# A ring of eight weight slots for 32 streamed experts, and the place of the tail's gate weights

## What was changed

The ring has eight slots. Piece number q of the stream (six per expert) goes to slot q mod 8, is loaded once piece q - 8 has been read, and TensorE waits on that slot's semaphore. The slots of six pieces repeat after four experts, so SyncE's and TensorE's loops are unrolled over four. The last expert, and any that follow it, use slots 2 to 7 with the rule of six slots. The gate weights go to slots 2 and 3 behind the last expert's pieces: one half when its first two pieces have been read, the other after the read-back of the first token tile. `g_final` is loaded last. VectorE's and ScalarE's loops keep one trip per expert.

```diff
-RING = 6
+RING = 8
 PPI = 6
+GROUP = 4
+LAST = RING - PPI
...
         ring = sb("ring", [P, RING, DC * 512])
-        early = sb("early", [P, 2, DC * 512])
...
-        wple = early[:, :, :].rearrange("p b n -> p (b n)").rearrange("p (c n) -> p c n", c=DC)
+        wple = ring[:, 2:4, :].rearrange("p b n -> p (b n)").rearrange("p (c n) -> p c n", c=DC)
...
-            for s in range(2):
-                load(1, s, early, ahead)
-            for s in range(2):
-                wait_used(FIRST, s)
-                load(2, s)
-            for s in range(2, PPI):
-                wait_used(FIRST, s)
-                load(1, s)
+            for q in range(RING, GROUP * PPI):
+                sp.wait_ge(piece_used, q - RING + 1)
+                load(q // PPI, q % PPI, slot_of(q))
             sp.wait_ge(items_ok, 1)
...
-            def load_around(i, between=None):
-
-                e = loaded(item(i, 1))
-                for s in range(2, PPI):
-                    if s == 4 and between is not None:
-                        sp.dma_start(wple[:, between * 4:between * 4 + 4, :],
-                                     w_gate_rows[:, between * 4:between * 4 + 4, :]).then_inc(tail_in[0], 16)
-                    wait_used(i, s)
-                    load(e, s)
-                e = loaded(item(i, 2))
-                for s in range(2):
-                    wait_used(item(i, 1), s)
-                    load(e, s)
...
+            def load_all(ld):
+                e = loaded(ld)
+                for s in range(PPI):
+                    sp.wait_ge(piece_used, lin(ld, PPI, s + 1 - RING))
+                    load(e, s, slot_of(ld[1] * PPI + s))
+
+            with sp.Fori(1, NE // GROUP - 1) as j:
+                for d in range(GROUP):
+                    load_all((j, d, GROUP))
+            for c in range(NE - GROUP, NE - 1):
+                load_all(at(c))
             nl = sp.value_load(cnti[0:1, 0:1], min_val=NE - 1, max_val=NE + EXTRA - 1)
-            with sp.Fori(NE - 2, nl) as j:
-                e = loaded((j, 1))
+            with sp.Fori(NE - 1, nl + 1) as j:
+                e = loaded((j, 0, 1))
                 for s in range(PPI):
-                    wait_used((j, 0), s)
-                    load(e, s)
-            wait_used((nl, 0), 0)
+                    sp.wait_ge(piece_used, lin((j, 0, 1), PPI, s + 1 - PPI))
+                    load(e, s, s + LAST)
+            sp.wait_ge(piece_used, PPI * (NE - 1))
...
+            sp.wait_ge(piece_used, nl * PPI + 2)
+            gate_weights(0)
+            sp.wait_ge(y_dma, nl * 16 + (16 * ND + 16))
+            rows_back(0)
+            gate_weights(1)
+            for t in range(1, NT):
+                rows_back(t)
+            sp.dma_start(gfin, A["g_final"].rearrange("(a n) -> a n", a=1).to_broadcast([P, D])).then_inc(tail_in[3], 16)
...
-            trip(SECOND)
-            with pe.Fori(1, DOUBLES[0] - 1) as j:
-                trip((j, 1))
+            for c in range(1, DOUBLES[0]):
+                trip(at(c))
             double(0)
-            with pe.Fori(DOUBLES[0], DOUBLES[1] - 1) as j:
-                trip((j, 2), (j, 1))
+            trip(at(DOUBLES[0] + 2), at(DOUBLES[0] + 1))
+            with pe.Fori(2, DOUBLES[1] // GROUP) as j:
+                for d in range(GROUP):
+                    trip((j, d + 1, GROUP), (j, d, GROUP))
+            for c in range(DOUBLES[1] // GROUP * GROUP, DOUBLES[1]):
+                trip(at(c + 1), at(c))
             double(1)
```

More of the change, by code:

```diff
@@ L118, in build, with piece4 @@
         area = sb("area", [P, 9216])
+        def piece4(slot):
+            return ring[:, slot, :].rearrange("p (c n) -> p c n", c=QC)
         def piece(slot):
@@ L127, in build @@
         vnew = [ring[:, 5, x * 1536:(x + 1) * 1536].rearrange("p (t n) -> p t n", t=3) for x in range(2)]
-        vcache = [early[:, 0, x * 2048:(x + 1) * 2048].rearrange("p (t n) -> p t n", t=4) for x in range(2)]
-        relb = early[:, 1, 0:4 * BW].rearrange("p (h n) -> p h n", h=4)
+        vcache = [ring[:, 6, x * 2048:(x + 1) * 2048].rearrange("p (t n) -> p t n", t=4) for x in range(2)]
+        relb = ring[:, 7, 0:4 * BW].rearrange("p (h n) -> p h n", h=4)
         o = 4 * BW
-        upto = early[:, 1, o:o + 576]
+        upto = ring[:, 7, o:o + 576]
         o += 576
-        causal = early[:, 1, o:o + BW]
+        causal = ring[:, 7, o:o + BW]
         o += BW
-        dlam = early[:, 1, o:o + 256]
+        dlam = ring[:, 7, o:o + 256]
         S = ring[:, 1, 0:4 * SW].rearrange("p (b n) -> p b n", b=4)
@@ L183, in build @@
         loadf = cut(COLS)
-        assert a <= 9216
+        assert a <= 9216 and all(d % GROUP == GROUP - 2 for d in DOUBLES)
         ident = sb("ident", [P, P])
@@ L236, in build @@
         pT = ring[:, 1, 3072:3712].rearrange("p (c n) -> p c n", c=2)
-        tsig = ring[:, 3, 1792:2816]
+        tsig = ring[:, 6, 0:1024]
         Yg = [v.rearrange("p (k n) -> p k n", n=D) for v in (ring[:, 4, :], ring[:, 5, :], area[:, 0:TOPK * D])]
@@ L270, in build @@
         wst = [sem(f"wst{i}") for i in range(RING)]
-        ahead = [sem(f"ahead{i}") for i in range(2)]
         piece_used = sem("piece_used")
@@ L279, in build @@
         pair_ok, need_ok, rank_ps, table_ps = sem("pair_ok"), sem("need_ok"), sem("rank_ps"), sem("table_ps")
-        tail_in = [sem(f"tail_in{i}") for i in range(3)]
+        tail_in = [sem(f"tail_in{i}") for i in range(4)]
         yg = [[sem(f"yg{i}_{k}") for k in range(TOPK)] for i in range(NT)]
@@ L339, in lin, with at, slot_of @@
         def lin(i, m, a=0):
-            reg, c = i
-            return c * m + a if reg is None else reg * m + (c * m + a)
+            reg, c, step = i
+            return c * m + a if reg is None else reg * (step * m) + (c * m + a)
         def item(i, d=0):
-            return (i[0], i[1] + d)
+            return (i[0], i[1] + d, i[2])
+        def at(c):
+            return (None, c, 1)
+        def slot_of(q):
+            return q % RING
         def gate_bank(t):
@@ L351, in ple_bank @@
             return (0, 6, 0)[t]
-        FIRST, SECOND = (None, 0), (None, 1)
+        FIRST = at(0)
         G_BANK, U_BANK, Y_BANK, ROWS_BANK, TOK_BANK, ACT_BANK, TAB_BANK, NUM_BANK = range(8)
@@ L385, in _, with load @@
                 sp.dma_start(vcache[x], A[n].rearrange(RE[n], p=P)).then_inc(vc_in, 16)
-            def load(e, s, into=None, done=None):
+            def load(e, s, slot):
                 src = wexp[s // 2][bass.ds(e, 1), s % 2].rearrange("a p c n -> (a p) c n") if not isinstance(e, int) else wexp[s // 2][e, s % 2]
-                sp.dma_start((ring if into is None else into)[:, s, :].rearrange("p (c n) -> p c n", c=QC), src).then_inc((done or wst)[s], 16)
-            def wait_used(i, s):
-                sp.wait_ge(piece_used, lin(i, PPI, s + 1))
+                sp.dma_start(piece4(slot), src).then_inc(wst[slot], 16)
             def load_logs(h):
@@ L423, in _ @@
             sp.wait_ge(out_dma, OUT_PRE)
-            load(0, 0)
+            load(0, 0, 0)
             sp.wait_ge(mixed_ok, 1)
             sp.wait_ge(o_ps, NO)
-            for s in (1, 2, 5):
-                load(0, s)
+            for q in (1, 2, 5, 6, 7):
+                load(q // PPI, q % PPI, q)
             sp.wait_ge(wo_ps, 2 * NT)
-            for s in (3, 4):
-                load(0, s)
-            for s in range(2):
-                load(1, s, early, ahead)
-            for s in range(2):
-                wait_used(FIRST, s)
-                load(2, s)
-            for s in range(2, PPI):
-                wait_used(FIRST, s)
-                load(1, s)
+            for q in (3, 4):
+                load(0, q, q)
+            for q in range(RING, GROUP * PPI):
+                sp.wait_ge(piece_used, q - RING + 1)
+                load(q // PPI, q % PPI, slot_of(q))
             sp.wait_ge(items_ok, 1)
@@ L478, in _ @@
-            wait_used((nl, 0), 0)
+                    sp.wait_ge(piece_used, lin((j, 0, 1), PPI, s + 1 - PPI))
+                    load(e, s, s + LAST)
+            sp.wait_ge(piece_used, PPI * (NE - 1))
             sp.dma_start(prow[:, 0:2, :], A["p_prompt"][0, 0].rearrange("(t p) n -> p t n", p=P)).then_inc(tail_in[2], 16)
             sp.dma_start(prow[0:DEC, 2, :], A["p_sample"][0, 0]).then_inc(tail_in[2], 16)
-            sp.dma_start(gfin, A["g_final"].rearrange("(a n) -> a n", a=1).to_broadcast([P, D])).then_inc(tail_in[2], 16)
@@ L482, in _, with gate_weights, rows_back @@
             sp.dma_start(wproj, A["w_ple_proj"][0].rearrange("(c p) n -> p c n", p=P)).then_inc(tail_in[1], 16)
-            sp.wait_ge(y_dma, nl * 16 + (16 * ND + 16))
-            for t in range(NT):
+            w_gate_rows = A["w_ple_gate"][0].rearrange("(c p) n -> p c n", p=P)
+            def gate_weights(h):
+                sp.dma_start(wple[:, h * 4:h * 4 + 4, :], w_gate_rows[:, h * 4:h * 4 + 4, :]).then_inc(tail_in[0], 16)
+            def rows_back(t):
                 r = ROWS[t]
```

(66 more changed lines are left out.)

## What the kernel has to compute

```python
def expert(acc, xs):
    wg, bg, wu, bu, wd, bd, c = xs
    g = jnp.minimum(hf @ wg + bg, SWIGLU_LIMIT)
    u = jnp.clip(hf @ wu + bu, -SWIGLU_LIMIT, SWIGLU_LIMIT)
    y = ((u + 1.0) * (g * jax.nn.sigmoid(SWIGLU_ALPHA * g))) @ wd + bd
    return acc + c[:, None].astype(y.dtype) * y, None
...
x = x + _moe(_rmsnorm(x, g_ffn), w_r, b_r, w_gate, b_gate, w_up, b_up, w_down, b_down)
x = x + (p_i @ w_ple_proj) * jax.nn.sigmoid(_rmsnorm(x, g_ple) @ w_ple_gate)
```

## Baseline

| what | before |
|---|---|
| time, median of 3 runs | 1305.39 us (1304.92 to 1306.88) |
| span of the profiled execution (its own) | 1312.3 us |
| TensorE matmul busy | 1208.1 us (92%) |
| VectorE, ScalarE, GpSimd busy | 313.2, 180.3, 75.4 us |
| moved by DMA | 453.84 MB, mean 346 GB/s |
| waits of TensorE for `w_up` and `w_gate` pieces | 46.3 and 5.4 us |
| the longest chain, by engine | TensorE 58%, DMA 38% |
| `early` <- `w_ple_gate` | 2 issues of 2048 KB, 15.7 us to landing |

### Profiler output for the unedited kernel

The page is one execution under the profiler, slowest core; times in us unless marked ns, Lnnn a source line. Parts: engine busy times, 40 slices in busy tenths (PEclk is TensorE's granted clock), DMA queues, the critical chain, the costliest instruction groups (busy, mean ns, idle before and its releaser), DMA issues.

```text
span 1312.3 us, 15798 instructions
## 1 busy us (share of the span) xinstructions
PE 1208.1 (92%) x5925; PEld 503.6 (38%) x5925; DVE 313.2 (24%) x880; ACT 180.3 (14%) x416; POOL 75.4 (6%) x143
## 2 busy tenths in 40 slices
PE   6999997989999999998989899999988889889886
PEld 5656665443333333333333333333333333333332
DVE  2333445352211211111111111212111111111153
ACT  2223333010100001000010000000000000000032
POOL 6000011000000000000000000000000000000000
PEclk9999976979999999999999999999999999999988
DMA  9651145469999999999999999999999999999751
GB/s 292 197 160 32 51 155 202 173 270 382 395 428 428 429 418 377 428 429 428 429 429 428 428 429 428 423 377 429 428 427 430 428 428 428 428 430 427 305 160 40
DMA packets 63956, 453.84 MB, mean 346 GB/s; under 512 B 9104, under 2 KB 26104, under 8 KB 39348
## 3 DMA queue, kind: packets, MB, share of 16 engines
q1 hardware_dynamic: 57728, 442.26, 81.9%
q0 software_dynamic: 4128, 10.78, 2.2%
q10 hardware_dynamic: 2068, 0.37, 0.2%
HBM read 444.16 MB, written 14.47 MB: 349 GB/s over the span
## 4 chain that ended last, share of the span: by engine, by line
PE 58%; DMA 38%; DVE 2%; ACT 1%; issue 1%; SPq 0%; POOL 0%; POOLq 0%; ACTq 0%; DVEq 0%
PE ps L826 54%; DMA ring<-in_w_up 37%; PE ps L838 1%; PE ps L1090 1%; DMA ring<-in_cache_fox_k 1%; PE ps L847 1%; ACT area L745 1%; PE ps L942 0%; PE ps L940 0%; PE ps L971 0%; DVE ring L1350 0%; PE ps L1233 0%; DVE H L1670 0%; DVE mx L1362 0%; PE ps L1021 0%
## 5 line engine op out<-in xcount | busy, mean ns | idle before, releaser
L826 PE MATMUL ps<-ring,area 128*64 128x512 f32 x3232 | 722.8, 596 | 58.4 <-DMA ring<-in_w_up 46.3
L826 PEld LDWEIGHTS ps<-ring,area 128*64 128x64 f32 x3232 | 224.4, 137 | 509.9 <-issue 397.9
L1526 DVE TENSOR_SCALAR area<-ps 128x512 f32<-128x512 f32 x32 | 22.1, 691 | 364.9 <-PE ps L826 364.9
L826 PE MATMUL ps<-H,area 128*64 128x512 f32 (+1 forms) x420 | 103.3, 609 | 1.1 <-DVE area L1501 1.1
L596 POOL DMA_INDIRECT expert_rows<-area,rowi x34 | 33.1, 973 | 939.7 <-ACT area L750 939.7
L826 PE MATMUL ps<-area 128*64 128x1 f32 (+7 forms) x756 | 81.1, 293 | 1.7 <-issue 1.2
L1532 DVE TENSOR_SCALAR area<-ps 128x512 f32<-128x512 f32 x34 | 23.5, 691 | 239.1 <-PE ps L826 230.1
L826 PE MATMUL ps<-hT,ring 128*128 128x320 f32 x256 | 74.3, 445 | 0.0
L826 PE MATMUL ps<-ring,hT 128*128 128x512 f32 (+2 forms) x224 | 72.7, 545 | 0.5 <-ACT hT L721 0.5
L735 ACT ACTIVATE area<-ps 128x512 f32<-128x512 f32 x35 | 20.9, 597 | 338.7 <-PE ps L826 338.7
L826 PEld LDWEIGHTS ps<-area 128*64 128x64 f32 (+4 forms) x756 | 38.8, 137 | 65.6 <-issue 63.1
(11 more groups left out here) (216 smaller groups left out, 616.8 us busy)
## 6 DMA issues: line engine op xcount, KB each, us to landing
ring<-in_w_up SPq DMA_DIRECT2D x64, 2048.0 KB, 25.8
ring<-in_w_down SPq DMA_DIRECT2D x64, 2048.0 KB, 22.4
ring<-in_w_gate SPq DMA_DIRECT2D x62, 2048.0 KB, 24.3
ring<-in_w_in SPq DMA_DIRECT2D x16, 512.0 KB, 8.6
ring<-in_w_in SPq DMA_DIRECT2D x2, 2048.0 KB, 9.3
ring<-in_w_o SPq DMA_DIRECT2D x2, 2048.0 KB, 14.8
early<-in_w_gate SPq DMA_DIRECT2D x2, 2048.0 KB, 18.8
early<-in_w_ple_gate SPq DMA_DIRECT2D x2, 2048.0 KB, 15.7
```

The source lines that it names most:

```text
L826: return T.matmul(out, lhsT, rhs, start=first, stop=last)
L1526: V.tensor_scalar(gate, ps[:, b, :], LIMIT, None, ALU.min).then_inc(g_sb, 1)
```

## Measured

Run time went down by 1.1%.

The changed kernel takes 1291.6 us (median of 4 runs, 1288.93 to 1295.68) against 1305.16 us (4 runs, 1304.7 to 1306.88): a ratio of 0.9885, 95% interval 0.9864 to 0.9906. By the medians it is faster by 13.6 us; the bounds of the ratio give an interval of 12.3 to 17.8 us (1305.16 us times 1 less each bound), and the ratio itself 15.0 us.

What follows compares the result with a forecast made beforehand. Transfers were taken to bound the kernel from 300 us until the last expert. Savings of 9.8 + 5.9 + 8.9 - 5 = 19.6 us, with 1 us charged for the tail, gave 1287 us, range 1279 to 1296.

Steps and rivals of the forecast that it cites:

- an expert ends when its 12.6 MB have landed: From 300 us to the last expert: queue at 429 GB/s sets each expert's end, TensorE busy 26.58 of 30 us.
- The sum for the experts: Over the experts: 9.8 + 5.9 + 8.9 - 5 = 19.6 us saved.
- 4.2 MB of gate weights out of the stream: At the two doubled experts: gate weights (given as 4 MB) leave the queue, saving 2 x 4.9 = 9.8 us.
- The dip at expert 1: Windows from 300 and 330 us: a full ring loses 4.1 and 1.8 us; the queue gains some 5.9 us.
- The dips at the doubled experts: Windows from 480 and 840 us: 4.5 and 4.4 us lost to a full ring, 8.9 us that two more slots take in.
- A dip of some 5 us to stay at the first doubled expert: First doubled expert: queue starts some 5.9 us further ahead, TensorE hardly earlier, so about 5 us of dip stays.
- the three other terms: Dips at expert 1 and the doubled experts, less the dip expected to stay: 5.9 + 8.9 - 5 us.
- The tail: After the last expert: half the gate weights fits before the read-back, half lands near 1258 us, second tile tight; 1 us charged.
- The rival: TensorE loses over 5 us per expert on unrolled instructions, period 31.1 instead of 29.7 us, ending near 1313 us; slower: chance 0.04.

Runs made afterwards that it cites:

- all six traces: Two profiled executions each of the kernel before and the changed kernel, one each with six pieces ahead and with bytes put back; spans 1287.2 to 1312.3 us.
- second trace: Kernel before and changed kernel each run again unaltered on another chip for another profile; 1305.24 us (one run) and 1288.7 us (4 runs), ratio 0.9838.

## Looking back

### Why the prediction was right

**The main cause.** While the experts run, the transfers set when they end. The queue of weights moves 429 GB/s; the end moves by the bytes that leave this queue, or by the time for which it stands still because every slot of the ring is full (a dip in its rate). The change made the experts shorter by 18.4 us (954.8 to 936.4, two traces each), and the tail longer by 1.2 us. The full gain needs both halves of the change. With the gate weights in the tail but pieces loaded only six ahead, the experts took 955.8 us and the kernel 1310.2 us, beside 1308.2 us of the kernel before on the same chip: the move alone is worth nothing. With pieces loaded eight ahead and 5.24 MB of other transfers put into the queue at the two doubled experts (each serves two items with one load of its weights), where 4.2 MB of gate weights had been, the experts took 946.0 us and the kernel 1300.48 us, beside 1288.7 us of the changed kernel. So the two slots save 8.8 us of the experts even then. Eight slots with the gate weights themselves in the stream was not run.

One step of the prediction was stated too simply: that an expert ends when its 12.6 MB have landed. In the changed kernel TensorE waits for no piece from the first expert product at 279.39 us until 655.6 us, and takes 26.1 us for an expert that is not doubled. Where it does wait, an expert takes 29.8 us (three from 1041.05 to 1130.32 us). TensorE first uses up what the queue is ahead; the transfers bound the end, not every expert.

**The sum for the experts (19.6 us forecast, 18.4 measured).** It had four terms:

- 4.2 MB of gate weights out of the stream, 9.8 us: they were worth it only because two more slots let the queue use the freed time. With pieces only six ahead, the dips at the doubled experts grew from 4.5 and 4.4 to 9.2 and 9.7 us, and took all of it.
- The dip at expert 1 (they are counted from 0), 5.9 us: gone. Its two windows, 300 to 360 us, rose from 370 and 403 to 429 and 427 GB/s, and fell back to 381 and 399 with pieces six ahead. That run differs from the changed kernel in this distance alone, so it was the full ring that held the queue, and not something else in these windows.
- The dips at the doubled experts, 8.9 us: nearly gone at the second, where 0.6 us are left.
- A dip of some 5 us to stay at the first doubled expert: it stayed (380 GB/s), with 3.4 us. The reason given was that the queue arrives there further ahead, while TensorE arrives hardly earlier. TensorE indeed runs past that place without a wait for a piece, and 2.6 MB of transfers that need no slot, put there, brought the rate there (480 to 510 us) from 380 to 428 GB/s: the queue had stood still for want of a slot.

These windows are not cut at the same events, and their dips add up to too much: 9.8 us and 5.9 + 8.9 - 3.4 - 0.6 make 20.6 us. Cut from the first refill of the ring to TensorE's last wait for a piece, the first trace of the kernel before (292.65 to 1226.50 us) and that of the changed kernel (284.93 to 1200.10 us) show, in 40 slices each:

```profile
GB/s 386 342 417 427 430 428 428 425 344 429 427 429 430 428 427 429 429 428 429 430 427 429 425 423 355 428 429 427 430 427 431 426 430 428 427 430 428 429 428 425
DMA packets 30014, 392.80 MB, mean 421 GB/s; under 512 B 4310, under 2 KB 4310, under 8 KB 6610
...
GB/s 386 431 427 427 428 426 426 430 364 428 427 426 431 425 427 428 430 430 428 425 430 428 428 428 419 429 427 428 428 427 428 429 428 428 429 428 427 429 426 428
DMA packets 28979, 388.95 MB, mean 425 GB/s; under 512 B 4278, under 2 KB 4278, under 8 KB 5554
```

The stretch fell from 933.85 to 915.17 us, by 18.7 us. The queues moved 3.85 MB less, which is 9.0 us at 429 GB/s, 0.8 less than the first term. The rest of each stretch, beyond its bytes at 429 GB/s, fell from 18.2 to 8.5 us, by 9.7 us; the three other terms together had forecast 5.9 + 8.9 - 5 = 9.8. The three dips are the low slices (342, 344 and 355 GB/s before; of them 364 and 419 are left). That 9.7 comes so near to 9.8 is in part luck, since errors in both directions cancel: the first doubled expert kept 3.4 us and not 5, the second 0.6 us and not nothing, and the dip at expert 1 measures 5.4 us in these slices (342 and 417 GB/s) and not 5.9. Why the bytes between the two points fell by 3.85 and not by 4.2 MB is not resolved; the cuts fall into pieces in flight.

**The tail (1 us forecast, 1.2 measured).** Half of the gate weights was expected to fit between the last expert and the read-back, the other half to land shortly before the gate product: forecast near 1258 us on the old clock, measured at about 1233 us of the new one, which is 1259 on the old (26.5 us later), 3.9 us before the product. The 1 us was charged for the second tile's rows, which come 5 us later; they cost TensorE no wait. So the size was right by luck: the 1.2 us are the first tile's eight transposes (1.97 us instead of 1.09) and the first part of the gate product behind them (9.75 instead of 9.29; both in the first traces, where the tails differ by 1.35 us), at a lower granted clock, and not a late transfer.

**The rival (slower through the unrolled program).** It needed a loss of over 5 us per expert. Instruction transfers rose from 20 to 38 packets (0.33 to 0.62 MB), but TensorE waited for issue 3.5 us in two places in both kernels, and in the stretches where it doesn't wait for pieces its period per expert is 26.1 us in both (300.88 to 326.99 us in the changed kernel, 308.60 to 334.71 before).

**The time.** 1287 us was forecast, 1291.6 and 1288.7 us were measured on two chips. The traces give 18.4 - 1.2 = 17.2 us of gain; the timed medians differ by 13.6 and 19.5 us, with intervals of 12.3 to 17.8 and 16.1 to 26.2 us, which both hold it. Between the traces of one kernel the attention part ahead of the experts moved by 8.8 us, enough to carry that difference; which part differed in the timed executions was not recorded.

### What to carry to other kernels

In a stretch that is bound by transfers, bytes that are moved out are worth their transfer time only if the queue can use it: look at the dips in its rate, and at what holds the buffers there, before counting them. Here, moving 4.2 MB out gained nothing as long as pieces were loaded six ahead. Size the ring for the step that holds its buffers longest (here a doubled expert, some 53 us of work on six pieces, against 26.1 us of a plain one), not for the steady step, which ran at full rate with six slots as well as with eight. Then put what was moved where the rate is low, and see that it lands before its first use.

### What the runs showed of the hardware that was not expected

The attention part, the same work in all six traces, took 278.4 to 287.3 us up to the first expert product. One early difference goes with it: TensorE's first 24 transposes after the cached keys, in the first trace of the kernel before (start, length, line, operation, tiles, shapes, count):

```profile
15.19 7.33 PE L838 MATMUL ps<-ident,H 128*128 128x128 f32 x24
```

and in its second trace:

```profile
14.80 4.92 PE L838 MATMUL ps<-ident,H 128*128 128x128 f32 x24
```

The changed kernel with 5.24 MB put back into the queue took 7.38 us for them, and started its experts at 286.15 us; the other three traces took 4.7 to 4.9 us, and started at 279.4 to 280.7 us. What makes the difference is not shown. So a single profiled execution can be some 9 us off in a part that a change doesn't touch; cut the traces at the same events before comparing spans.

In the tail TensorE's clock fell at slightly different places around the same 3.86 us of waiting for the first normalized tile. Windows over the wait and the transposes behind it, of the kernel before:

```profile
1255.00:1258.70 3.70, 0.00 (x0) 0.00 (x0) 1.20 (x3) 2.01 (x3) 0.75 (x2) 1.00 1.05 425
1258.70:1262.00 3.30, 1.09 (x8) 0.86 (x8) 3.23 (x4) 2.09 (x8) 0.00 (x0) 0.66 1.05 209
```

and of the changed kernel:

```profile
1228.50:1232.30 3.80, 0.00 (x0) 0.00 (x0) 1.29 (x2) 2.06 (x3) 0.75 (x2) 0.92 1.03 417
1232.30:1236.50 4.20, 1.97 (x8) 1.57 (x8) 2.24 (x2) 2.17 (x8) 0.00 (x0) 0.50 1.02 403
```

In the changed kernel the clock was already at half (0.50, the level of 1.2 GHz) when the transposes began; before, it fell behind them or at their very end (0.66 in the mean of the window, 0.95 over the transposes alone, 1258.78 to 1259.87 us). That is 0.9 us, most of what the tail lost, and the second traces show the same lengths, 1.97 and 1.09 us. Why it fell earlier is not shown.
